# The heads of a latent attention, taken two at a time

**Profile.** How to read it: one execution, slowest core, us unless ns; L and a number is a source line. 1 busy time by engine, 2 the same in 40 slices (tenths; PEclk the granted TensorE clock), 3 DMA queues, 4 the chain that set the end, 5 groups by cost and what they waited for, 6 DMA issues and landing times.

```text
span 2604.5 us, 35355 instructions
## 1 busy us (share of the span) xinstructions
PE 2459.0 (94%) x14874; PEld 2003.8 (77%) x14874; DVE 1161.2 (45%) x1954; ACT 983.0 (38%) x1545; POOL 227.5 (9%) x82
## 2 busy tenths in 40 slices
PE   7999999999889999999999999989989978988997
PEld 4777777887657778877777877479978856777997
DVE  3322334345654233334323335835554486633664
ACT  4222223334333222223212223644444644654543
POOL 0000000001000000000000003020003562123000
PEclk8999999999989999999999999989999988998998
DMA  7445443224424442224445232025542201113452
GB/s 272 179 163 202 184 152 107 97 80 170 153 101 158 177 170 101 69 87 167 167 181 202 107 114 100 23 98 172 187 143 102 84 1 50 49 50 112 160 195 84
DMA packets 53072, 336.62 MB, mean 129 GB/s; under 512 B 5681, under 2 KB 7729, under 8 KB 21041
## 3 DMA queue, kind: packets, MB, share of 16 engines
q1 hardware_dynamic: 52912, 334.35, 35.8%
HBM read 333.28 MB, written 1.05 MB: 128 GB/s over the span
## 4 chain that ended last, share of the span: by engine, by line
PE 86%; DVE 7%; ACT 4%; issue 3%; DMA 0%; DVEq 0%; SPq 0%; POOL 0%; ACTq 0%
PE bank L1472 84%; PE bank L1481 2%; DVE temp L1988 1%; DVE column L2261 1%; ACT w_hi L1801 1%; DVE w_lo L2000 0%; DMA h<-tokens 0%; DVE temp L2277 0%; DVE l_q L2252 0%; DVE h L1988 0%; DVE temp L2248 0%; ACT y_hi L1844 0%; DVE e_short L2219 0%; ACT temp L1819 0%; DVE temp L2376 0%
## 5 line engine op out<-in xcount | busy, mean ns | idle before, releaser
L1472 PE MATMUL bank<-n_hi,w_hi 128*128 128x512 f32 (+1 forms) x2312 | 819.7, 355 | 30.5 <-DVE w_lo L2000 11.1
L1472 PE MATMUL bank<-n_hi,w_lo 128*128 128x512 f32 (+1 forms) x2312 | 808.9, 350 | 0.0
L1472 PE MATMUL bank<-n_lo,w_hi 128*128 128x512 f32 (+1 forms) x2312 | 808.6, 350 | 0.0
L2000 DVE TENSOR_TENSOR w_lo<-raw,w_hi 128x2048 fp32r<-128x2048 f32 (+3 forms) x205 | 411.5, 2010 | 659.6 <-ACT w_hi L1801 659.5
L1801 ACT ACTIVATE w_hi<-raw 128x2048 fp32r<-128x2048 f32 (+3 forms) x251 | 419.8, 1675 | 571.3 <-DMA raw<-ffn_in 253.6
L1472 PEld LDWEIGHTS bank<-n_hi,w_hi 128*128 128x128 f32 x2312 | 445.1, 193 | 93.7 <-issue 22.1
L1472 PEld LDWEIGHTS bank<-n_hi,w_lo 128*128 128x128 f32 x2312 | 444.3, 192 | 56.1
L1472 PEld LDWEIGHTS bank<-n_lo,w_hi 128*128 128x128 f32 x2312 | 445.4, 193 | 52.4
L2428 POOL TENSOR_TENSOR w_lo<-raw,w_hi 128x2048 fp32r<-128x2048 f32 (+2 forms) x46 | 179.9, 3913 | 2114.2 <-ACT w_hi L1801 2114.2
L1472 PE MATMUL bank<-a_hi,w_hi 128*128 128x512 f32 (+1 forms) x880 | 308.2, 350 | 0.0
L1472 PE MATMUL bank<-a_hi,w_lo 128*128 128x512 f32 (+1 forms) x880 | 305.3, 347 | 0.0
(11 more groups left out here) (334 smaller groups left out, 2450.0 us busy)
## 6 DMA issues: line engine op xcount, KB each, us to landing
raw<-ffn_in SPq DMA_DIRECT2D x88, 1024.0 KB, 6.9
raw<-ada SPq DMA_DIRECT2D x72, 1024.0 KB, 4.9
raw<-ffn_out SPq DMA_DIRECT2D x32, 768.0 KB, 5.0
raw<-mod SPq DMA_DIRECT2D x24, 1024.0 KB, 4.9
raw<-up SPq DMA_DIRECT2D x22, 1024.0 KB, 4.8
raw<-ffn_out SPq DMA_DIRECT2D x32, 640.0 KB, 4.3
raw<-even_in SPq DMA_DIRECT2D x12, 1024.0 KB, 4.9
raw<-mix_out SPq DMA_DIRECT2D x8, 1024.0 KB, 4.7
```

The costliest lines, as they stand in the source:

```text
L1472: return pe.e.matmul(out, lhs, rhs, start=start, stop=stop, skip_group_check=True)
L2000: tt_(out, raw, hi.bitcast(F32), ALU.subtract).then_inc(*up("w_lo", i))
```

**Starting point.**

- median of 3 runs: 2607.32 us
- profiled execution: 2606.33 us, span 2604.5 us
- PE busy: 2459.0 us (94% of the span)
- DVE busy: 1161.2 us (45%)
- ACT busy: 983.0 us (38%)
- POOL busy: 227.5 us (9%)
- chain that ended last: PE 86%, DVE 7%, ACT 4%, issue 3%
- mean granted clock of PE: 0.971

**Computes.**

```python
def attend(q_nope, q_rope, k_nope, k_rope, v):
    s = (jnp.einsum("bqhd,bkhd->bhqk", q_nope, k_nope)
         + jnp.einsum("bqhr,bkr->bhqk", q_rope, k_rope)) * ATTN_SCALE
    p = jax.nn.softmax(s.astype(jnp.float32), axis=-1).astype(v.dtype)
    return jnp.einsum("bhqk,bkhd->bqhd", p, v)

mix_x = jnp.concatenate([attn_x, ssd_x], axis=-1) @ w_out[l]
```

**Change tried.** Two heads that share a tile of the output, and a block of queries, become one item, `two_heads`. It puts both heads' scores in one round, and both softmaxes advance together, round by round. `latent_out` issues the matmuls of both heads, key block by key block, in turns, into the lower and the upper 64 partitions of one bank. One copy and one split of 128 partitions follow instead of two of 64. The pair has the same six rounds as a head had.

The items of a group are now four pairs. Behind them follow two, two, three and three of the next group's projections; in the last group an empty item, which fills one round, follows each pair.

```diff
--- before.py
+++ after.py
@@ -1312,26 +1312,38 @@
             v_ready[g] = self.copy_out(mem["l_v"][g % 2][:, 2 * pair:2 * pair + 2, :],
                                        bank[:, :].rearrange("p (t c) -> p t c", t=2), done, freed=group_free(g), give=bank)
 
-        def head(g, h, qb):
-            bank, freed = self.banks.take()
-            e = next(self.ids)
-            self.add("latent_scores", id=e, bank=bank, freed=freed, q=mem["l_q"][g % 2][0:QD, h, qb * P:(qb + 1) * P],
-                     k=mem["l_k"][g % 2][0:QD, h, :], q_ready=q_ready[g, h], k_ready=k_ready[g, h])
+        def two_heads(g, pair, qb):
+            hs, scored = (2 * pair, 2 * pair + 1), []
+            for h in hs:
+                bank, freed = self.banks.take()
+                e = next(self.ids)
+                self.add("latent_scores", id=e, bank=bank, freed=freed, q=mem["l_q"][g % 2][0:QD, h, qb * P:(qb + 1) * P],
+                         k=mem["l_k"][g % 2][0:QD, h, :], q_ready=q_ready[g, h], k_ready=k_ready[g, h])
+                scored.append((bank, e))
             yield
-            buf, buf_freed = buffers.take()
-            m = yield from self.softmax(bank, ("latent_scores", e), QD ** -0.5, None, buf, buf_freed)
-            yield
-            rows = slice((h % 2) * V_DIM, (h % 2) * V_DIM + V_DIM)
+            bufs = [buffers.take() for _ in hs]
+            parts = [self.softmax(bank, ("latent_scores", s), QD ** -0.5, None, buf, freed)
+                     for (bank, s), (buf, freed) in zip(scored, bufs)]
+            turned = [None, None]
+            while None in turned:
+                for i, part in enumerate(parts):
+                    try:
+                        next(part)
+                    except StopIteration as end:
+                        turned[i] = end.value
+                yield
+            rows = [slice(i * V_DIM, (i + 1) * V_DIM) for i in range(2)]
             out, freed = self.banks.take()
-            self.add("latent_out", id=e, out=out[rows, 0:P], freed=freed, ready=m, v_ready=v_ready[g], p=buf,
-                     v=mem["l_v"][g % 2][:, :, h * V_DIM:(h + 1) * V_DIM])
-            buffers.give(buf, ("latent_out", e))
+            self.add("latent_out", id=e, outs=[out[r, 0:P] for r in rows], freed=freed, ready=turned, v_ready=v_ready[g],
+                     p=[buf for buf, _ in bufs], v=[mem["l_v"][g % 2][:, :, h * V_DIM:(h + 1) * V_DIM] for h in hs])
+            for buf, _ in bufs:
+                buffers.give(buf, ("latent_out", e))
             ended[g] = ("latent_out", e)
             yield
             t, freed = self.temps.take()
-            m = self.copy_out(t[rows, 0:P], out[rows, 0:P], ("latent_out", e), freed=freed, give=out)
-            tile, at = (g * HEADS_AT_ONCE + h) // 2, slice(qb * P, (qb + 1) * P)
-            m = self.split_out(mem["y_hi"][rows, tile, at], mem["y_lo"][rows, tile, at], t[rows, 0:P], m, self.m_y)
+            m = self.copy_out(t[:, 0:P], out[:, 0:P], ("latent_out", e), freed=freed, give=out)
+            tile, at = g * HEADS_AT_ONCE // 2 + pair, slice(qb * P, (qb + 1) * P)
+            m = self.split_out(mem["y_hi"][:, tile, at], mem["y_lo"][:, tile, at], t[:, 0:P], m, self.m_y)
             self.temps.give(t, m)
             self.attended = m
 
@@ -1342,13 +1354,11 @@
         items = [beside] + projections(0)
         for g in range(M_HEADS // HEADS_AT_ONCE):
             ahead = projections(g + 1) if g + 1 < M_HEADS // HEADS_AT_ONCE else []
-            for h in range(HEADS_AT_ONCE):
-                for qb in range(X_TILES):
-                    items.append(head(g, h, qb))
-                    if h:
-                        n = 2 if (h, qb) != (3, 1) else len(ahead)
-                        items += ahead[:n]
-                        ahead = ahead[n:]
+            for n, (pair, qb) in enumerate((pair, qb) for pair in range(HEADS_AT_ONCE // 2) for qb in range(X_TILES)):
+                items.append(two_heads(g, pair, qb))
+                many = (2, 2, 3, 3)[n]
+                items += ahead[:many] or [iter(())]
+                ahead = ahead[many:]
         self.interleave(items)
 
     def second_ffn(self, dest):
@@ -1702,12 +1712,14 @@
         pe.wait_ge(*at(*freed))
         mm(bank[:, :], q, k, True, True).then_inc(*up("latent_scores", id))
 
-    def latent_out(id, out, freed, ready, v_ready, p, v):
-        pe.wait_ge(*at(*ready))
+    def latent_out(id, outs, freed, ready, v_ready, p, v):
+        for r in ready:
+            pe.wait_ge(*at(*r))
         pe.wait_ge(*at(*v_ready))
         pe.wait_ge(*at(*freed))
         for k in range(TT):
-            m = mm(out, v[:, k, :], p[:, k, :], k == 0, k == TT - 1)
+            for i in range(2):
+                m = mm(outs[i], v[i][:, k, :], p[i][:, k, :], k == 0, k == TT - 1)
         m.then_inc(*up("latent_out", id))
 
 
```

**Estimate beforehand.** PE was taken to bound groups 0 to 2, engines waiting for each other the last. Terms of -12.5 and -0.5 us gave -13.0: 2593.3 from the profiled execution, 2594.3 as median; range 2588 to 2602.

**After the run.** Change in run time: -0.66%.

The changed kernel takes 2589.68 us (median of four runs, 2587.92 to 2593.29) beside 2606.99 us for the kernel before on the same chip: a ratio of 0.9934, with a 95% interval from 0.9923 to 0.9946. The forecast was 2594.3 us. The profiled execution took 2589.93 us, its span is 2588.1 us.

What follows compares the result with a forecast made beforehand.

Steps and rivals of the forecast that it cites:

- Sums of values, emptyings and scores: PE, groups 0 to 2: sums (O) 10.7, emptyings 1.0, scores (S) 1.2 less, one transposition (T) more; together 12.5 us less.
- the scan's block: Scan's output product on PE, 16 instructions alternating between column halves in 1.07 us, taken as a pair's sum of values (O).
- Rival 3: Column halves don't overlap in a pair's sum of values: 2.04 us a pair, 2605 us in all; chance 0.07.
- T does not wait for the second head: Pairs' transpositions (T) wait for two softmaxes, costed at nothing: over 5 us of other PE work at a group's first pair.
- Rival 2: Transpositions wait for the second head's scaling, 0.65 us on 12 pairs, 7.8 us given back: 2602 us; chance 0.15.
- Stops in groups 0 to 2: PE's idle time behind GpSimd's subtractions and at group 0's start: taken as unchanged, 3 us either way for the subtractions.
- Rival 4: Slower: GpSimd's subtractions become PE idle time, with more half clock, 15 to 21 us added: say 2613 us; chance 0.06.
- Beside a subtraction on GpSimd VectorE stands: VectorE stands still under GpSimd's subtraction: an addition into l_q took 4.74 us beside one of 4.54.
- The last group: Final four heads, no projections mixed in: VectorE's low part delays the scales; 26.7 us, 0.5 less; bounds 23.2 and 28.
- rival 1: Last group follows PE, pairs at 3.9 us, giving 4 us instead of 0.5: 2590.8 us; chance 0.12.
- The layout: Last group worked out from durations: last maxima start at 16 us, last scales end at 22.2, split ends at 26.
- The stop ahead of the third O: Last group: PE stands about 3.5 us before the third pair's sum of values; some 1 us lost if the clock halves.

Runs made afterwards that it cites:

- The experiment with the sums apart: Changed kernel, with the second head's sum of values, copy and split one round later, so other PE blocks stand between the sums: 2600.01 us.
- A later split: One more yield ahead of copy and split: on the changed kernel 2585.15 us, repeated 2584.85; on the kernel before 2613.31 us.

**Why the prediction was right, and where its sizes were off.**

The direction, the mechanism and the place were right. The median is 4.6 us below the forecast; the stage fell by 17.7 instead of 13.0 us. The median is inside the stated range (2588 to 2602), 1.7 us above its lower end, and just under the forecast's own 2590 to 2599. Part of that is luck: both mis-sized terms below err to the same side, and 1.3 us from outside the stage, for which nothing was forecast, took some of it back.

- *Sums of values, emptyings and scores: 12.5 us less work for PE in groups 0 to 2.* Measured 12.6 (106.8 to 94.2 us busy, with 10.2 us at half clock in both). O was taken at 1.07 from the scan's block and is 1.03, S at 1.82 and is 1.82. The scan's block is not quite of the same order: `ssd_y` issues two matmuls into one half and then two into the other, and they still overlap in 1.07 us. The experiment with the sums apart gives the overlap and emptyings 11.4 us, against 11.7 in the sum.
- *The rule of the Trainium skill that a weight load overlaps matmuls only where the row group differs* ("TensorE: Matmul & The Clock Gate", Part 3, The mechanism) did not hold here: 16 loads and 16 matmuls of two column halves on the same 128 rows pass in 1.03 us. Rival 3 is out.
- *T does not wait for the second head.* Waits for the scaled weights fell to 5.4 us. Of the twelve T in groups 0 to 2 only four wait, 0.3 to 2.9 us, each behind a subtraction on GpSimd. Rival 2 is out.
- *Stops in groups 0 to 2: no change, 3 us either way.* They fell by 2.8 us, at the edge of that range. The working of the single stops was close: 0.34 us of wait each in groups 0 and 1 where 0 to 0.6 was worked out, 1.2 and 2.9 in group 2 where "about 2 and 3" stood. But its sum was not entered: for group 1 it already gave about 1 us less than the 1.3 idle before, which came (0.3), and "no change" was taken all the same; group 2 came another 0.7 lower, and group 0, which was not worked out, 1.1. This is the first mis-sized term, 2.8 us. Rival 4 fell with it. The prediction had also read the earlier trace rows too widely: three of its eight waits (2.7 us) lie in the last group, and one stop of group 0 was not before a T but before an S (2181.14), for `l_k`:

```profile
PE bank L1472 <- DVE l_k L2282: 2.3, 1, 2.3
```

  In the changed kernel this stop is 3.2 us and one of 1.6 for a copy came to it, while T's waits in group 0 fell from 4.1 to 0.3; the 1.1 us are the balance.
- *Beside a subtraction on GpSimd VectorE stands.* So it was again, 4.62 us beside 4.58 in the changed kernel, and the addition takes 0.42 with the subtraction elsewhere. The Trainium skill ("Trainium Architecture — The Big Picture", What this means for kernel authors) calls the port that these two engines share an exclusive lock; the scaling of 2.76 instead of 0.49 us beside a subtraction of 2.61 agrees.
- *The last group: 26.7 us, held by the low part ahead of the scales.* It took 24.85, 2.3 us less than before and not 0.5. The hold is as described, and taking it away gave the 4 us of rival 1 and a little more (20.65; rival 1 had 23.2). Its size was off: from the third pair's maxima to the fourth's it takes 5.47 us, not 6.3. The layout added up durations, but the operations follow each other sooner than they last. ScalarE ahead of that low part:

```profile
2293.49 0.69 ACT L1945 ACTIVATE temp<-bank,column 128x512 f32<-128x512 f32 x1 [0.57 <-DVE column L2276]
...
2294.30 0.69 ACT L1945 ACTIVATE temp<-bank,column 128x512 f32<-128x512 f32 x1
...
2294.98 1.07 ACT L1953 ACTIVATE h<-bank 128x512 f32<-128x512 f32 x2
```

  The two exponentials start 0.81 us apart, not 0.89 with the accumulator's read, and the two copies take 1.07, not 1.20. The low part ends 4.4 us after the first maximum began, not 4.9, and the scales behind it take 1.1, not 1.4. So the last maxima start 14.2 us after the group's first S instead of 16 and the last scales end at 19.8 instead of 22.2. This is the second mis-sized term, 1.9 us at the group's end, where half clock took part of it back. The stop ahead of the third O was there (2.76 us; 3.5 foreseen), and half clock behind it:

```profile
2303.50:2308.70 5.20, 3.27 (x24) 2.36 (x21) 0.77 (x4) 2.82 (x7) 0.00 (x0) 0.50 0.00 0
2308.70:2313.70 5.00, 5.00 (x23) 5.00 (x24) 0.00 (x0) 1.24 (x1) 3.68 (x1) 0.50 0.00 0
```

These windows show the granted clock at 0.50, 1.2 GHz, to the end of the group and for 5 us of the output projection. The forecast had counted 1 us for it; the second window alone, with PE busy throughout, holds about 2.5 us of lost work. That part falls behind the stage.
- *Outside the stage nothing was forecast.* The profiled executions differ there by +3.0 us before and -1.7 us behind it. The first is not the change's, whose program is the same up to there: the edited kernels with the same program there began the stage between 2175.2 and 2182.4 us, and 112.6 us ahead of the stage stand at half clock instead of 105.8. The second is of the clock: matmul by matmul, the output projection is 2.2 us late within its first 3 us, and later two stretches of 6.8 us at half clock are 3.4 us long and a third is missing, which gives 3.4 us back; the last 0.5 us come at the end of the program. Why the same wait is followed by more or less time at half clock in different kernels stays open.

Of the signs that the prediction named, these came as said: O as one block of 1.03 us, 16 copies and high parts as long as before, waits before T far below 20 us. The stage at 133 us and the last group at 26 to 27 did not come (128.7 and 24.85). "More stretches at half clock than before" was named as a sign of being wrong; it came (20.5 us begun in the stage, 10.2 before), and the time fell all the same.

**What to carry to other kernels.**

Two products of this shape, with 64 columns of weights each, are best put in the two column halves in alternation: 16 instructions took 1.03 us with the matmuls alternating, 1.07 in turns of two matmuls (the scan), 1.51 one half after the other, 2.04 with other work between. Where engines run fixed lists, a change of pairing is also a change of order: look which instruction that waits for another engine stands ahead of what the bounding engine needs, and move it one round (here 4.4 us more, 2584.85 us). The same line in the kernel before cost 6.1 us, so it has to be measured in each order. Judge such edits by the stage in the trace too, which repeated to 0.05 us in both kernels that were traced twice, since the median mixes in other stretches and their clock.

**What was not expected of the hardware.**

- The column halves overlap without alternation, too: of two blocks of eight in turn, the second starts when the fifth of the first has started, and both take 1.51 us, not 2.04.
- The stage repeats to 0.05 us between two executions of one kernel, the stretches at half clock included, in both kernels that were traced twice. In one of them the executions differ by 1.5 us, all ahead of the stage.
- A later split, the same line in both kernels, gave 4.4 us in one order and cost 6.1 us (median 2613.31 against 2607.16) in the other.
